# Attention regrouped by head, a unit's first products one step later, and the second map's factor moved into the addition

### What is the reference?

```python
def diff_attention(q1, q2, k1, k2, v, lam):      # per block of queries, 4 heads
    s1 = einsum('bqhd,bkhd->bhqk', q1, k1) * scale
    s2 = einsum('bqhd,bkhd->bhqk', q2, k2) * scale
    p = softmax(s1) - lam * softmax(s2)
    return einsum('bhqk,bkhe->bqhe', p, v)
...
y_b = rms_norm(y_b, subln_g[l]) * (1.0 - lam_init)          # per head
y = concatenate([y_a, y_b, y_c], axis=-1) @ w_out[l]
```

### Which lines change?

The order of the 12 units becomes, head by head: first half of the sample, prompts, second half. In the first step of every unit but the first the products with the values are not issued; they follow in the second step, ahead of that step's own. `unit_out` now takes one bank after the other (reciprocal, division) and multiplies the second map by its factor in the same instruction that adds the two, so the small multiplication of the reciprocals is gone. Layer 0's conditioning products sit at other steps. In the output projection the first row of each token tile waits, before its product with head 3's rows, for the unit that holds that tile.

```diff
-    ADA_MM = dict(zip((4, 12, 24, 36, 48, 60, 70, 80), range(8, 24, 2)))
-    ADA_TURN = dict(zip((7, 18, 30, 42, 54, 66, 76, 86), range(8, 24, 2)))
+    ADA_MM = dict(zip((4, 14, 24, 36, 46, 56, 68, 78), range(8, 24, 2)))
+    ADA_TURN = dict(zip((8, 17, 28, 39, 50, 60, 72, 82), range(8, 24, 2)))
...
     UNITS = []
-    for n in range(12):
-        i = len(UNITS)
-        if n % 2 == 1 and n < 8:
-            h = n // 2
+
+    for i in range(12):
+        h, n = divmod(i, 3)
+        if n == 1:
             UNITS.append(dict(i=i, h=h, nb=(h // 2) * 4 + h % 2, nkc=2, y0=0, halves=[(0, 256, 0, 1280, [10, 11]), (256, 256, 256, 1536, [12, 13])]))
         else:
-            h, qi = divmod(n // 2 if n < 8 else n - 4, 2)
+            qi = n // 2
             UNITS.append(dict(i=i, h=h, nb=(h // 2) * 4 + 2 + h % 2, nkc=10, y0=512 + qi * 512,
                               halves=[(0, 512, 512 + qi * 512, 0, list(range(10)))]))
...
             for g in range(len(STEPS)):
                 if g + 2 < len(STEPS):
                     scores(l, g + 2)
-                pv(l, g)
+
+                if g == 0 or STEPS[g][1] > 0:
+                    if g > 1 and STEPS[g][1] == 1:
+                        pv(l, g - 1)
+                    pv(l, g)
...
                 for k in range(8):
...
-                    if g == 16 and k == 0:
-                        e.wait_ge(*psum.emptied(("yb", l, 11)))
+                    if m == 0 and k == 5:
+
+                        e.wait_ge(*psum.emptied(("yb", l, (10, 9, 11)[t])))
...
-            inverse(0)
-            e.wait_ge(*dve_o.at((l, i, 0, "r")))
-            divide(0)
-            inverse(1)
-            inverse(2)
-            e.wait_ge(*dve_o.at((l, i, 2, "r")))
-            e.tensor_scalar(out=RZ[:, b, 4:8], in0=RZ[:, b, 4:8], scalar1=LAM[:, 8 + l:9 + l], scalar2=None,
-                            op0=ALU.mult).then_inc(*dve_o.up((l, i, "lam")))
-            e.wait_ge(*dve_o.at((l, i, "lam")))
-            divide(1)
-            divide(2)
+            for n in range(3):
+                inverse(n)
+                e.wait_ge(*dve_o.at((l, i, n, "r")))
+                divide(n)
             for n in range(3):
                 e.wait_ge(*psum.emptied(("o", l, i, n)))
-            e.tensor_tensor(out=OS[:, b, 0:4, :], in0=OS[:, b, 0:4, :], in1=OS[:, b, 4:8, :],
-                            op=ALU.add).then_inc(*dve_o.up((l, i, "y")))
+            e.scalar_tensor_tensor(out=OS[:, b, 0:4, :], in0=OS[:, b, 4:8, :], scalar=LAM[:, 8 + l:9 + l], in1=OS[:, b, 0:4, :],
+                                   op0=ALU.mult, op1=ALU.add).then_inc(*dve_o.up((l, i, "y")))
```

### What does the profiler show before the change?

How to read it: one execution, slowest core, us unless ns; L and a number is a source line. 1 busy time by engine, 2 the same in 40 slices (tenths; PEclk the granted TensorE clock), 3 DMA queues, 4 the chain that set the end, 5 groups by cost and what they waited for, 6 DMA issues and landing times.

```text
span 1472.2 us, 23401 instructions; the slowest of 8 cores (1460.1 to 1472.2 us)
## 1 busy us (share of the span) xinstructions
PE 1316.2 (89%) x7794; PEld 669.6 (45%) x7794; DVE 565.3 (38%) x1057; ACT 574.0 (39%) x848; POOL 89.4 (6%) x179
## 2 busy tenths in 40 slices
PE   1658988888999999999997998788999999999996
PEld 1434444555444444444443444445444444444445
DVE  1134785664651222221114487464561211111125
ACT  1336447778461111111126555878472111111112
POOL 3010000000001111100000000000000000000000
PEclk9658999899999999999999999999999999999997
DMA  9480423435055766643223232000033222332214
GB/s 164 130 122 30 73 44 62 69 59 84 4 87 87 123 106 116 114 78 55 43 40 50 66 65 44 15 2 2 1 58 58 52 46 47 58 54 40 40 25 172
DMA packets 34160, 95.15 MB, mean 65 GB/s; under 512 B 7680, under 2 KB 10880, under 8 KB 34048
## 3 DMA queue, kind: packets, MB, share of 16 engines
q0 software_dynamic: 24784, 74.82, 30.9%
q1 hardware_dynamic: 9264, 18.83, 4.1%
HBM read 157.96 MB, written 10.49 MB: 114 GB/s over the span
## 4 chain that ended last, share of the span: by engine, by line
PE 72%; DVE 9%; ACT 7%; issue 7%; DMA 5%; SPq 1%; DVEq 0%; ACTq 0%; POOLq 0%
PE PS L756 26%; PE PS L783 8%; PE PS L739 6%; PE PS L716 5%; PE PS L429 4%; PE PS L549 4%; PE PS L796 3%; PE PS L809 3%; ACT ARENA L970 3%; DMA STG<-xin 3%; PE PS L457 2%; PE PS L533 2%; PE PS L402 2%; PE PS L391 1%; PE PS L471 1%
## 5 line engine op out<-in xcount | busy, mean ns | idle before, releaser
L756 PE MATMUL PS<-HY,RING 128*128 128x512 bf16 x1728 | 378.9, 379 | 1.4 <-DVE ARENA L1376 1.4
L756 PEld LDWEIGHTS PS<-HY,RING 128*128 128x128 bf16 x1728 | 167.1, 98 | 202.8 <-issue 6.9
L980 ACT ACTIVATE XB<-PS 128x512 bf16<-128x512 f32 x132 | 70.7, 596 | 371.0 <-PE PS L756 330.5
L970 ACT ACTIVATE ARENA<-PS,NBA 128x1024 bf16<-128x1024 f32 x176 | 186.2, 1114 | 40.0 <-PE PS L534 38.5
L1376 DVE TENSOR_TENSOR ARENA<-PS,XB 128x512 bf16<-128x512 f32 x132 | 84.4, 684 | 224.9 <-PE PS L756 167.0
L852 ACT ACTIVATE SQ<-X 128x512 bf16<-128x512 f32 x120 | 72.9, 626 | 249.3 <-DVE X L1369 248.8
L1369 DVE SCALAR_TENSOR_TENSOR X<-PS,MOD,X 128x512 f32<-128x512 f32 x96 | 72.0, 750 | 217.0 <-PE PS L796 149.7
L549 PE MATMUL PS<-ARENA 128*128 128x129 bf16 x1408 | 124.8, 230 | 24.5 <-DVE TMPF L1326 23.5
L429 PE MATMUL PS<-HY,RING 128*128 128x512 bf16 x576 | 135.5, 385 | 6.5 <-DVE TMPF L1193 5.5
L783 PE MATMUL PS<-ARENA,RING 128*128 128x512 bf16 x576 | 127.9, 379 | 0.7 <-DVE ARENA L1376 0.7
L549 PEld LDWEIGHTS PS<-ARENA 128*128 128x128 bf16 x1408 | 86.9, 102 | 75.0 <-issue 71.9
(11 more groups left out here) (150 smaller groups left out, 1277.8 us busy)
## 6 DMA issues: line engine op xcount, KB each, us to landing
RING<-w_ffn_in POOLq DMA_DIRECT2D x44, 512.0 KB, 6.4
RING<-w_ada POOLq DMA_DIRECT2D x24, 512.0 KB, 9.2
STG<-w_ada POOLq DMA_DIRECT2D x24, 512.0 KB, 6.2
RING<-w_in POOLq DMA_DIRECT2D x18, 512.0 KB, 8.1
RING<-w_ffn_out POOLq DMA_DIRECT2D x16, 512.0 KB, 6.1
STG<-xin SPq DMA_DIRECT2D x12, 512.0 KB, 4.2
yout<-STG SPq DMA_DIRECT2D x12, 512.0 KB, 2.9
RING<-w_out POOLq DMA_DIRECT2D x8, 512.0 KB, 7.7
```

The source lines that it names most:

```text
L756: ins = e.matmul(PS[:, base + t, :], slot[:, k, jj * 128:jj * 128 + 128], HY[:, k, tile(t)], start=(k == 0), stop=(k == 7))
L970: e.activation(out=EB[:, eb:eb + 2, :], in_=PS[:, sbk:sbk + 2, :], func=AF.Exp, scale=0.125, bias=NBA[:, U["nb"]:U["nb"] + 1]).then_inc(*p ...
```

### How fast was the old version?

| | before |
|---|---|
| time, median of 3 | 1473.02 us (lowest 1472.63) |
| profiled execution, its own time | 1473.72 us |
| its span, slowest core | 1472.2 us (cores 1460.1 to 1472.2) |
| granted TensorE clock, mean by core | 0.954 to 0.967 |
| PE busy | 1316.2 us (89%) |
| ACT busy | 574.0 us (39%) |
| DVE busy | 565.3 us (38%) |
| exponentials (L970) | 186.2 us, x176, 1114 ns each |
| ACT idle before them | 40.0 us, most of it until scores (L534) |
| products with the values (L549) | 124.8 us, x1408 |
| PE idle before them | 24.5 us, most of it until the division (L1326) |

### What was predicted before the run?

ScalarE's exponentials were taken to set the pace in attention, stopping only at unit boundaries. Savings of 10.5 + 8 - 1, about 17.5 us, gave 1455.5 us, 8 times in 10 between 1447 and 1465 us.

### Did it help?

The edit saved 1.1% of the run time.

| | before | after |
|---|---|---|
| time, median | 1472.83 us | 1455.11 us (1453.67 to 1457.98, 4 runs) |
| ratio | 1 | 0.9888, 95% interval 0.9865 to 0.9910 |
| span of the profiled execution | 1472.2 us | 1452.1 us |

What follows compares the result with a forecast made beforehand.

Steps and rivals of the forecast that it cites:

- The mechanism: Attention's unit boundaries: scores running ahead of blocked products give VectorE about 1.08 us more; boundaries between sample units then cost almost nothing.
- Layer 1: Layer 1's attention: saves 10 to 11 of the 14.0 us that ScalarE loses at unit boundaries.
- about 2 us back at each of four: Layer 1's boundaries with prompts: of stops of 1.00 and 1.69 us, only about 1 us at the second division stays.
- Layer 0: Layer 0's attention: most of TensorE's 11.5 us of waits for the division go, 8 us; conditioning products stay and only move.
- The projection's term: Output projection: first row waits about 2 us per layer behind the last division, but only about 0.5 us is new.
- The division's term: End of a unit on VectorE: the factor in the addition shortens the chain by some tenths, mostly off the path.
- The rival: Attention after prompts: 16 delayed products starve ScalarE as long one step later, projection adds 2 us per layer: 1477 us; no chance given.

### Why was the prediction right, with two terms off?

The total was forecast as 1455.5 us and came out as 1455.11 us. The parts were less exact than the sum: layer 1's attention was forecast 4.8 us too high and layer 0's 4.6 us too low, and that these two cancelled is luck.

**The mechanism holds.** A unit is one head's work for 512 sample queries (10 steps) or for both prompts (2 steps), and its first products with the values are blocked until VectorE has divided the unit before out of their banks. The forecast said that scores running ahead of the blocked products would take most of ScalarE's stops at unit boundaries away. With the later products alone, put into the kernel before, the stages of attention and projection lost 14.7 of 16.6 us; with everything but them only 5.7 us. This is the main cause of the measured gain: ScalarE's idle time before the exponentials fell from 40.0 to 24.2 us over both layers (26.2 us with the later products alone), at equal busy time (186.2 and 185.4 us). Boundaries between sample units went from 1.00 to 0.35 us in layer 1 (one of them to 0.70 us), where the forecast had almost nothing left.

**Layer 1 was over-sized: forecast 10 to 11 us, measured 5.7 us (122.6 to 116.9 us).** The step that failed is "about 2 us back at each of four" boundaries with prompts, 8 us in all: ScalarE stops twice there, and the second stop was to fall to about 1 us. Measured, the four gave back 2.5 us together on the slowest core and 4.2 us on one that kept its clock. The first stops went, but in heads 1 to 3 the second stayed: 1.56 to 1.69 us before on the slowest core, 1.50 to 2.23 us after over all cores. A prompt unit lasts two steps, about 2.1 us of exponentials, and dividing one unit out of the banks takes VectorE 2.2 us, 3.0 us with the addition behind it, so the second division ends late. With an older unit's copy, the squares and the sums, VectorE works with no pause over 0.2 us from the first division to the second unit's sums. In head 0, where no older unit's copy stands between the two divisions, the second stop is 0.85 us. Moving this 0.75 us copy behind the second division in the other heads shortened the stop to 0.91 us, but ScalarE then waited 0.52 us for the delayed sums: over the stage 1.5 of 2.0 us came back, and it took 115.8 us. So the forecast priced the division's latency, where, as far as the runs show, VectorE's queue of two units sets the boundary.

A smaller share is TensorE's clock. After the waits at such a boundary the scores took 0.60 us on some cores instead of 0.39 us and 8 products 1.05 instead of 0.63 us, the lower of its two levels (1.2 for 2.4 GHz). Cores with a mean granted clock of 0.97 in this stage took 115.9 us, those at 0.93 took 117.3 to 118.0 us. In the changed kernel, layer 1's attention on a core of each kind (granted clock, DMA share and GB/s last):

```profile
core 1: us, PE busy (x) PEld busy (x) DVE busy (x) ACT busy (x) POOL busy (x), PEclk, DMA share, GB/s
...
900.00:1018.00 118.00, 96.49 (x957) 58.76 (x955) 64.01 (x139) 102.05 (x122) 0.53 (x1) 0.93 0.03 6
...
core 4: us, PE busy (x) PEld busy (x) DVE busy (x) ACT busy (x) POOL busy (x), PEclk, DMA share, GB/s
895.00:1011.00 116.00, 92.69 (x961) 56.91 (x960) 64.06 (x138) 101.45 (x121) 0.53 (x1) 0.97 0.03 6
```

The Trainium skill, "TensorE: Matmul & The Clock Gate", section "A second HAM failure mode: psum-queue depth-cycling", says that short idle spells between groups of products that cycle through PSUM banks can make the clock swing between its two levels. The trace agrees only in part: on core 1 the drop follows waits of 0.92, 0.42 and 0.28 us, the last two for banks, but the same three waits stand at this boundary on every core, and four of the eight kept the higher level there. What decides it stays open.

**Layer 0 was under-sized: forecast 8 us, measured 12.6 us (124.6 to 112.0 us).** The forecast took the conditioning products (those that layer 0's attention carries at 8 of its steps) as a fixed cost that only moves. In the kernel before, four of the eight pairs stood in the first step after prompts, on top of TensorE's wait there. ScalarE's stops at two of these places, before:

```profile
264.14 1.11 ACT L970 ACTIVATE ARENA<-PS,NBA 128x1024 bf16<-128x1024 f32 x1 [2.29 <-PE PS L534]
...
282.30 1.11 ACT L970 ACTIVATE ARENA<-PS,NBA 128x1024 bf16<-128x1024 f32 x1 [2.97 <-PE PS L534]
```

They are longer than layer 1's 1.69 us. Two things cure this, and each alone does much of it: with the later products alone the stage lost 10.2 us (to 114.4 us), with the order and steps but no later products 5.6 us (to 119.0 us); together 12.6 us, less than the sum. The clock rose with it: six cores of before had a granted 0.92 to 0.93 in this stage (124.4 to 125.1 us) and one 0.98 (121.7 us), and the cores of after had 0.96 to 1.00 (112.7 to 110.0 us). By the difference between cores of one kernel this is worth about 2 of the 12.6 us, an estimate.

**What the forecast did not see: order and conditioning steps belong together.** With later products in all four cases, layer 0's attention took 114.4 us with both old (and the old division, worth 0.2 us in this layer), 112.0 us with both new, but 122.3 us with the old order and new steps, and 128.8 us with the new order and old steps. In either mismatched case TensorE waits 10.3 us in this stage on the slowest core for bank 7, where conditioning products and transposed units both land; in the long waits, about 3 us each, VectorE empties it only behind a whole division; with the old steps the granted clock fell besides, to 0.88 to 0.92. The order by itself gave the attention nothing: with the old one, layer 1's took 117.1 us for 116.9 us.

**The projection's term was right on cores that kept their clock: forecast 0.5 us per layer, measured 0.5 us in layer 0 and 0.4 us in layer 1 on half of the cores; on the other half layer 1's took 2.0 us more (48.3 to 50.3 us).** TensorE now waits 2.10 us for head 3's rows, early in the projection of layer 1, where it waited 1.80 us for the first statistics before:

```profile
1021.87 0.75 DVE L1362 TENSOR_SCALAR HY<-PS,GSUB 128x512 bf16<-128x512 f32 x1
...
1022.76 0.38 PE L721 MATMUL PS<-HY,RING 128*128 128x512 bf16 x1 [2.10 <-DVE HY L1362]
...
1027.68 0.38 PE L402 MATMUL PS<-SQ,ONES 128*128 128x512 bf16 x1
```

The old wait (L402) is gone. On this core, one of the slower half, four products behind the new wait took 1.91 us where four took 1.03 us before: TensorE ran at its lower level there, which the forecast did not price. With the old order, which has no such wait, the projections took 48.1 and 48.2 us.

**The division's term was right in kind.** It was called some tenths, mostly off the path; with the old form put back layer 0 stayed at 112.2 us and layer 1 took 1.5 us more, of which 0.3 to 0.9 us stand between cores of equal granted clock.

**The rival fell.** It said that the pairs of delayed products would starve ScalarE as long as before, one step later, at 1477 us. Stops as long as before remained only at the second stop behind prompts, and the 16 products do not explain all of it: 0.66 of 1.57 us went when one copy was moved in VectorE's order.

### What carries over to other kernels?

When a producer blocks on a buffer that cannot be doubled, let it first issue the work for the engine that sets the pace and come back to the blocked work a step later; this took about 15 us here with no operation removed. Size the gain boundary by boundary: where the freeing engine has two units to clear in close succession, look at its whole queue; here moving one item in it took 2.0 us of waits away in one place and put 1.5 us back in another. Work slotted into fixed steps is tied to the order around it through shared banks, so an order and its slots have to be moved and timed together.

### What did the runs show that was not expected?

- A small copy that frees a bank costs far more than its 0.75 us when it stands behind a division in its engine's order: TensorE waited 3.79 us for it, ScalarE then 4.06 us, and three such places and their after-effects made a stage of 116.9 us take 129.0 us.
- TensorE fell to its lower clock after waits of under 1 us each at the boundaries with prompts, on some cores and not on others in the same execution (115.9 to 118.0 us for the same stage), though at the second head's boundary the waits before the drop are the same on all cores to 0.01 us. With the stop 0.7 us shorter (one copy per head moved), all eight cores took 115.8 us, in one execution.
